# A macaron layer on eight cores: the second down phase block by block, with block 2's residual in it

### Which function is being tuned?

```python
x += 1/2 * gate1 * post1(SwiGLU_1(mod(pre1(x))))
x +=       gateM * postM(W_out [RG-LRU group | HGRN2 group](mod(preM(x)) @ W_in))
x += 1/2 * gate2 * post2(SwiGLU_2(mod(pre2(x))))

def rms_norm(x, w):      # pre and post norms
    return x * rsqrt(mean(x * x) + EPS) * w
def swiglu(h, w_gate, w_up, w_down):
    return (silu(h @ w_gate) * (h @ w_up)) @ w_down   # D_MODEL 1024, D_FF 2816
# RG-LRU: causal conv of 4, gates, linear recurrence over 2048 steps, 512 wide
# HGRN2: 4 heads of 128, chunks of 64: scores, state update, norm, gate
```

### Which lines change?

In the second down phase all eight chunks of block 2 come first, then block 3's; the phase proper has 12 weight visits instead of 8, and four groups of block 3 stay deferred. Block 2's norm is taken in the phase, and its residual adds go into the last two groups of the phase and the entry. Of the next norm's scaled chunks, block 0's go with groups 9 and 10, and block 1's move to the entry and to unit 0. The first unit's f and u stand one down group sooner, and the last deferred group stands behind the second unit's f. Block 3's residual takes two chunks in each of units 1 to 4.

```diff
@@ module level
-SPLIT = PLAIN[:8] + [(dc, 0) for dc in range(4, 8)] + [(dc, 1) for dc in range(4, 8)]
+SPLIT = [(dc, 0) for dc in range(8)] + [(dc, 1) for dc in range(8)]
+TMP_NORM = {7: 8, 8: 7}
-VISITS = (0, 8, 20)
+VISITS = (0, 8, 24)
@@ vector_sum: the last square sum of a block
-        out = k.sumb[which[1]]
-        if which[0] == "own":
+        out = sum_tile(k, p, which)
+        if (p, which) == (1, ("own", 0)):
+            dve.wait_ge(k.pe_down, 24)
+        elif which[0] == "own":
@@ new helpers: two tiles of the mixer's region hold block 2's sum and rstd
+def sum_tile(k, p, which):
+    return k.u.khE[:] if (p, which) == (1, ("own", 0)) else k.sumb[which[1]]
+def rstd_tile(k, r):
+    return k.u.g if r == 8 else k.rstd[r % 2]
@@ scalar_rstd
-    if r >= 2:
-        act.wait_ge(k.dve_tmp, 8 * (r - 1))
+    if r >= 2 and r != 8:
+        act.wait_ge(k.dve_tmp, 72 if r == 9 else 8 * (r - 1))
@@ vector_tmp
+    r = TMP_NORM.get(i // 8, i // 8)
     if i % 8 == 0:
-        dve.wait_ge(k.act_rstd, i // 8 + 1)
+        dve.wait_ge(k.act_rstd, r + 1)
@@ gpsimd_ffn, gpsimd_down: weight visits of the second down phase
-        for dc in range(LAST_B if p == 3 else 0, 8):
+        for dc in range(LAST_B if p == 3 else 0, 12 if p == 1 else 8):
-    dc = v if v < 8 else v - 4
-    groups = 2 * v + 2 if p != 1 or v < 4 else v + 5
+    dc = v % 8
+    groups = 2 * v + 2 if p != 1 else v + 1
@@ tensor_ffn
-        for dc in range(8):
+        for dc in range(12 if p == 1 else 8):
-            for bi in range(1 if p == 1 and dc >= 4 else 2):
-                last = bi == 1 or (p == 1 and dc >= 4)
+            for bi in range(1 if p == 1 else 2):
+                last = bi == 1 or p == 1
...
                     for b in range(2):
                         tensor_sum(k, p, ("next", b), k.pb[b])
+                    if p == 1:
+                        tensor_down_sum(k, 1, 0)
@@ scalar_entry
-    scalar_shifts(k, 3)
-    scalar_down(k, 1, 12)
+    k.n_act.tmp += 8
     scalar_thn(k, 0)
     scalar_lf(k, 0)
-    scalar_shifts(k, 2)
-    scalar_down(k, 1, 13)
+    scalar_down(k, 1, 12)
+    scalar_shifts(k, 1)
     scalar_ub(k, 0)
     scalar_eP(k, 0)
     scalar_eN(k, 0)
+    scalar_down(k, 1, 13)
     scalar_ucb(k, 0)
+    scalar_vtok(k, 0)
+    scalar_shifts(k, 2)
     scalar_down(k, 1, 14)
-    scalar_vtok(k, 0)
-    scalar_rstd(k, k.pb[4], 7, k.pe_dsum)
     scalar_shifts(k, 2)
-    k.n_act.tmp += 16
@@ which scaled chunks of the next norm go with which down group
+def shift_chunks(p, g):
+    if p == 1:
+        return {9: range(0, 4), 10: range(4, 8)}.get(g, ())
+    return range(3 * (g - 10), min(16, 3 * (g - 9))) if g >= 10 else ()
@@ scalar_next_half
         for b in range(2):
             scalar_rstd(k, k.pb[b], 4 * p + 1 + b, k.pe_dsum)
+        if p == 1:
+            scalar_rstd(k, k.pb[4], 7, k.pe_dsum)
...
-        for i in range(3 * (g - first - 1), min(16, 3 * (g - first))):
+        for i in shift_chunks(p, g):
@@ vector_ffn
-                first = 9 if p == 1 else 10
-                for i in range(3 * (g - first), min(16, 3 * (g - first + 1))) if g >= first else ():
+                for i in shift_chunks(p, g):
                     vector_scaled(k, ln, b0 + i // 8, i % 8)
...
+                if p == 1 and g >= 10:
+                    vector_ffn_residual(k, 2, range(0, 1) if g == 10 else range(1, 4))
@@ tensor_prompt (gpsimd_prompt loads the weights in the same new order)
+    tensor_f(k, 0)
     tensor_deferred(k, 0)
-    tensor_down_sum(k, 1, 0)
-    tensor_f(k, 0)
+    tensor_u(k, 0)
     tensor_deferred(k, 1)
-    tensor_u(k, 0)
-    tensor_deferred(k, 2)
...
         if i == 0:
-            tensor_deferred(k, 3)
+            tensor_deferred(k, 2)
         if 0 <= i + 1 < NU:
             tensor_f(k, i + 1)
+        if i == 0:
+            tensor_deferred(k, 3)
@@ scalar_gth, unit 0: its tile held block 2's rstd
+    else:
+        act.wait_ge(k.dve_x, 24)
@@ vector_prompt
-RESIDUAL = {1: ((2, range(4, 6)),), 2: ((2, range(6, 8)), (3, range(0, 1))), 3: ((3, range(1, 4)),),
-            4: ((3, range(4, 8)),)}
+RESIDUAL = {i: ((3, range(2 * i - 2, 2 * i)),) for i in range(1, 5)}
...
         if i == 0:
-            vector_ffn_residual(k, 2, range(3, 4))
+            vector_scaled_next(k, range(14, 16))
@@ vector_entry
-    vector_scaled_next(k, range(9, 12))
-    vector_sum(k, 1, ("own", 1), 4)
-    dve.wait_ge(k.pe_down, 28)
+    vector_ffn_residual(k, 2, range(4, 7))
+    vector_bc(k, 0)
     dve.memset(k.cP, 0.0).then_inc(m["zero"], 1)
     dve.memset(k.hst, 0.0).then_inc(m["zero"], 1)
-    vector_scaled_next(k, range(12, 14))
-    vector_bc(k, 0)
-    vector_sum(k, 1, ("own", 1), 5)
+    vector_sum(k, 1, ("own", 1), 4)
+    vector_ffn_residual(k, 2, range(7, 8))
+    vector_scaled_next(k, range(8, 9))
     dve.wait_ge(m["zero"], 2)
     vector_conv(k, 0)
     vector_khT(k, 0)
-    vector_sum(k, 1, ("own", 1), 6)
+    vector_sum(k, 1, ("own", 1), 5)
+    vector_scaled_next(k, range(9, 11))
     vector_qT(k, 0)
     vector_ktok(k, 0)
-    vector_scaled_next(k, range(14, 16))
-    vector_ffn_residual(k, 2, range(0, 3))
+    vector_sum(k, 1, ("own", 1), 6)
+    vector_scaled_next(k, range(11, 14))
     vector_sum(k, 1, ("own", 1), 7)
```

More of the change, by code:

```diff
@@ L565, in tensor_sum @@
     pe.wait_ge(k.dve_dsum, sums_until(p, which))
-    pe.matmul(bank[:, :], k.ones_d[:], k.sumb[which[1]], start=True, stop=True).then_inc(k.pe_dsum, 1)
+    pe.matmul(bank[:, :], k.ones_d[:], sum_tile(k, p, which), start=True, stop=True).then_inc(k.pe_dsum, 1)
+def sum_tile(k, p, which):
+    return k.u.khE[:] if (p, which) == (1, ("own", 0)) else k.sumb[which[1]]
 def sums_of(p, g):
@@ L586, in scalar_rstd @@
     act.wait_ge(sem or k.pe_sq, summed)
-    if r >= 2:
-        act.wait_ge(k.dve_tmp, 8 * (r - 1))
+    if r >= 2 and r != 8:
+        act.wait_ge(k.dve_tmp, 72 if r == 9 else 8 * (r - 1))
     if F1_NORM <= r < F1_NORM + 2:
         act.wait_ge(k.m["res"], 32)
-    t = k.rstd[r % 2]
+    t = rstd_tile(k, r)
     act.activation(out=t[:], in_=bank[:, :], func=AF.Ln, bias=k.eps[:]).then_inc(k.act_ln, 1)
@@ L623, in vector_tmp @@
     k.n_dve.tmp += 1
+    r = TMP_NORM.get(i // 8, i // 8)
     if i % 8 == 0:
-        dve.wait_ge(k.act_rstd, i // 8 + 1)
+        dve.wait_ge(k.act_rstd, r + 1)
     if i % 2 in k.n_dve.tmp_free:
         dve.wait_ge(*k.n_dve.tmp_free[i % 2])
-    r = i // 8
-    dve.scalar_tensor_tensor(k.tmp[i % 2][:], in0, col, k.rstd[r % len(k.rstd)][:], ALU.mult,
+    dve.scalar_tensor_tensor(k.tmp[i % 2][:], in0, col, rstd_tile(k, r)[:], ALU.mult,
                              ALU.mult).then_inc(k.dve_tmp, 1)
@@ L973, in tensor_deferred @@
 def tensor_deferred(k, d):
-    wd = [tensor_ring(k, ("down", 1, 8 + d, lo)) for lo, hi in DPARTS]
+    wd = [tensor_ring(k, ("down", 1, 12 + d, lo)) for lo, hi in DPARTS]
     tensor_down_group(k, 1, 12 + d, wd, True)
@@ L1127, in scalar_shifts @@
     for i in range(count):
-        scalar_shift(k, 1, k.hT[k.n_act.tmp // 8 % 2], k.n_act.tmp % 8, k.n_act.tmp)
+        scalar_shift(k, 1, k.hT[1], k.n_act.tmp % 8, k.n_act.tmp)
         k.n_act.tmp += 1
 def scalar_entry(k):
-    scalar_shifts(k, 3)
-    scalar_down(k, 1, 12)
+    k.n_act.tmp += 8
     scalar_thn(k, 0)
     scalar_lf(k, 0)
-    scalar_shifts(k, 2)
-    scalar_down(k, 1, 13)
+    scalar_down(k, 1, 12)
+    scalar_shifts(k, 1)
     scalar_ub(k, 0)
@@ L1684, in gpsimd_prompt @@
 def gpsimd_prompt(k):
-    gpsimd_down(k, 1, 8)
     gpsimd_in(k, "f", 0, 12)
-    gpsimd_down(k, 1, 9)
+    gpsimd_down(k, 1, 12)
     gpsimd_in(k, "u", 0, 0)
-    gpsimd_down(k, 1, 10)
+    gpsimd_down(k, 1, 13)
     for i in range(NU + 3):
@@ L1699, in gpsimd_prompt @@
         if i == 0:
-            gpsimd_down(k, 1, 11)
+            gpsimd_down(k, 1, 14)
         if 0 <= i + 1 < NU:
             gpsimd_in(k, "f", i + 1, 12)
+        if i == 0:
+            gpsimd_down(k, 1, 15)
         if 0 <= i < NU:
@@ L2377, in vector_ffn_residual @@
         if c == 0:
-            k.nc.vector.wait_ge(k.act_y, 28 if blk == 2 else 32)
+            k.nc.vector.wait_ge(k.act_y, 24 if blk == 2 else 32)
         vector_residual(k, blk, c, k.yv[blk - 2][:, c, :], k.G[0])
```

### Where does the old version spend its time?

One profiled execution on the slowest core, in us unless ns is written; L12 is line 12 of the kernel. 1 busy time (PEld: TensorE's weight loads), 2 busy tenths in 40 slices (PEclk: granted clock), 3 DMA queues, 4 the chain that ended last, 5 costly groups with the idle time before them and its releaser, 6 DMA issues.

```text
span 1414.2 us, 26141 instructions; the slowest of 8 cores (1408.1 to 1414.2 us)
## 1 busy us (share of the span) xinstructions
PE 1303.5 (92%) x8821; PEld 665.9 (47%) x8821; DVE 682.1 (48%) x1253; ACT 633.7 (45%) x1069; POOL 256.9 (18%) x489
## 2 busy tenths in 40 slices
PE   1799999999999998778998987899999999999997
PEld 0355444444444444334454443344444444444787
DVE  2312112345422247888888888476642345422033
ACT  3311113461121467768988887742223462111122
POOL 2212211112221132111221121111111211121000
PEclk8799999999999999989999998999999999999999
DMA  9978986559997598555786674756975845796112
GB/s 198 150 105 118 177 160 85 70 82 140 141 138 108 75 130 122 74 79 77 100 114 95 94 111 68 101 78 116 201 130 83 122 70 95 161 153 102 27 43 81
DMA packets 91361, 154.63 MB, mean 109 GB/s; under 512 B 10208, under 2 KB 32096, under 8 KB 90080
## 3 DMA queue, kind: packets, MB, share of 16 engines
q0 software_dynamic: 69840, 126.97, 64.2%
q1 hardware_dynamic: 21392, 25.99, 5.9%
HBM read 266.82 MB, written 13.05 MB: 198 GB/s over the span
## 4 chain that ended last, share of the span: by engine, by line
PE 75%; DVE 8%; issue 7%; ACT 6%; DMA 3%; DVEq 0%; ACTq 0%; POOLq 0%
PE pb L896 21%; PE pb L907 21%; PE pb L967 12%; PE pb L789 5%; PE pb L1830 5%; PE pb L1899 3%; DMA ring<-w_ada 3%; DVE tmp L629 2%; PE pb L1887 2%; DVE regC L2490 1%; PE pb L460 1%; DVE regC L2566 1%; ACT regA L607 1%; DVE sg L2422 1%; PE pb L1006 1%
## 5 line engine op out<-in xcount | busy, mean ns | idle before, releaser
L896 PE MATMUL pb<-regA,ring 128*128 128x512 bf16 x1408 | 335.1, 381 | 4.1 <-DVE regA L657 2.7
L907 PE MATMUL pb<-regA,ring 128*128 128x512 bf16 x1408 | 333.6, 380 | 0.3 <-ACT rs L1184 0.3
L1255 DVE TENSOR_TENSOR regC<-sg,pb 128x512 bf16<-128x512 f32 x176 | 120.8, 687 | 390.2 <-PE pb L907 365.1
L1085 ACT ACTIVATE sg<-pb 128x512 f32<-128x512 f32 x176 | 105.0, 597 | 407.2 <-PE pb L896 404.0
L967 PE MATMUL pb<-regC,ring 128*128 128x512 bf16 x1056 | 231.5, 379 | 0.0
L907 PEld LDWEIGHTS pb<-regA,ring 128*128 128x128 bf16 x1408 | 138.0, 98 | 168.1 <-issue 3.2
L896 PEld LDWEIGHTS pb<-regA,ring 128*128 128x128 bf16 x1408 | 131.4, 98 | 153.5 <-issue 8.1
L1830 PE MATMUL pb<-regA,ring 128*128 128x512 bf16 x640 | 157.6, 392 | 2.7 <-ACT sqm L2134 1.4
L967 PEld LDWEIGHTS pb<-regC,ring 128*128 128x128 bf16 x1056 | 102.3, 98 | 121.3
L1830 PEld LDWEIGHTS pb<-regA,ring 128*128 128x128 bf16 x640 | 60.6, 100 | 73.8 <-issue 17.5
L430 POOL DMA_DIRECT2D ring<-w_down x93 | 49.1, 529 | 222.6 <-PE pb L967 123.9
(11 more groups left out here) (276 smaller groups left out, 1551.5 us busy)
## 6 DMA issues: line engine op xcount, KB each, us to landing
ring<-w_in POOLq DMA_DIRECT2D x96, 256.0 KB, 4.8
ring<-w_gate POOLq DMA_DIRECT2D x88, 256.0 KB, 7.1
ring<-w_up POOLq DMA_DIRECT2D x88, 256.0 KB, 6.7
ring<-w_ada POOLq DMA_DIRECT2D x72, 256.0 KB, 7.2
ring<-w_down POOLq DMA_DIRECT2D x62, 256.0 KB, 5.3
ring<-w_out POOLq DMA_DIRECT2D x40, 256.0 KB, 4.7
xT_sb<-xT SPq DMA_DIRECT2D x4, 2048.0 KB, 14.0
ring<-w_down POOLq DMA_DIRECT2D x31, 192.0 KB, 5.5
```

The costliest lines, as they stand in the source:

```text
L896: mm = pe.matmul(pg[:], wg[:, c, :], k.hT[bi][:, c, :], start=(c == 0), stop=(c == 7))
L907: mm = pe.matmul(pu[:], wu[:, c, :], k.hT[bi][:, c, :], start=(c == 0), stop=(c == 7))
L1085: act.activation(out=k.sg[n % 2][:], in_=k.pb[n % 2][:], func=AF.Silu).then_inc(k.act_silu, 1)
L1255: dve.tensor_tensor(k.actT[bi][:, j, :], k.sg[n % 2][:], k.pb[2 + n % 2][:], ALU.mult).then_inc(k.dve_act, 1)
```

### What were the times without the change?

| | us |
|---|---|
| median of 3 runs | 1415.53 (1414.05 to 1415.7) |
| profiled execution, its own time | 1415.41 |
| its span, slowest core (all cores 1408.1 to 1414.2) | 1414.2 |
| PE busy | 1303.5 (92%) |
| DVE busy | 682.1 (48%) |
| ACT busy | 633.7 (45%) |
| w_down loads, issue to landing | 5.3 median |

### What was expected?

The prediction saw the bound pass from TensorE to a chain over three engines, through VectorE's residual pairs in the units. It summed 4.7 + 1 + 3 - 5.8 = +2.9 us and predicted 1418.5 us, range 1411.5 to 1426.

### What happened to the run time?

Run time stayed within half a per cent, up by 0.37%.

| | before | changed |
|---|---|---|
| median, us (14 runs each) | 1415.42 | 1419.30 |
| ratio to the kernel before | | 1.0037 (95% interval 1.0027 to 1.0048) |

The change makes the kernel slower, by 3.9 us between the medians. In 3 of the 14 executions before and in 1 of those of the changed kernel the cores of a die ran at a lower granted clock and took longer; the ratio leaves these out, and the medians of the others, 1414.46 and 1419.19 us, lie 4.7 us apart. The ratio by itself stands for 5.2 us (3.8 to 6.8). The prediction was 1418.5 us with a range of 1411.5 to 1426.

The account below looks back on a forecast made before the run.

Parts of the forecast that it names:

- The first state products slip by one group, +4.7 us: Unit 0's entry: a down group that stood ahead of wa now stands behind it, delaying the first state products 4.7 us.
- The prediction's count of that work: VectorE ahead of unit 0's convolution: 5.4, 5.0, 4.4, 1.2, 0.7, 1.5 and 0.8 us, from 520.2 to about 534.
- the 520.2 that is named: Time in us from which the prediction counts VectorE's work, beginning with 5.4 us for the tenth group.
- the stated end of 534: VectorE's entry work, through block 1's first scaled chunk, ends about 534 us; ScalarE's copy of u then ends near 535.4.
- The last sum waits for the deferred group, +1: Unit 0's entry: the last sum waits for the deferred group directly ahead of the first state products, adding 1 us.
- rstd and two shifts precede Sb, +3: ScalarE before the first o product: rstd waits for two scaled chunks, two shifts precede Sb, adding 3 us.
- Four pairs less on the chain, -5.8: Units 2 to 4: four VectorE residual pairs of 1.46 us each leave the chain, saving 5.8 us.
- No stall for the weights: Second down phase: single-block visits need about 150 GB/s, rows show 144 to 158, so no stall is added.

### Why was the prediction right, and where its terms fell short?

**The main cause.** The change makes the first unit of the mixer late by more than the lighter units give back. From the start of the second down phase to the first o product the kernel took 96.17 us before and 107.37 after (mean over the cores), 11.2 us more; from the first to the last o product it took 320.83 and then 313.36, 7.5 us less. Two orders make the entry late. With the deferred down groups put back in their places the changed kernel took 1.0004 times the kernel before instead of 1.0037; with Sb ahead of block 3's rstd and shifts 1.0000; with both 0.9966 (1409.89 us against 1414.61 on that chip). The two gains of 0.33% and 0.37% add up to the 0.71% of both. So the block-wise phase with the residual in it is worth having, and the order of its entry costs more than it brings.

**"The first state products slip by one group, +4.7 us": right in mechanism, short in size.** The claim was that v and wa wait for VectorE, which does block 2's residual pairs ahead of the convolution, and that the down groups which had filled that time now stand behind wa. The first d product came 7.3 us later. Of these, 4.9 went when the groups were put back, which is one group. The other 2.4 were not in the sum: the prediction left wa where it was, and on core 2 wa ran 81.65 us after the start of the phase instead of 79.12. With the groups back this part stays (88.51 us to the first d against 86.12), so it is VectorE's longer work and not TensorE's order.

The prediction's count of that work holds in its items and fails in its start. The items add up to 19.0 us, and the trace has them at 19.0: from 515.59 to 534.56 us on core 2. But 19.0 us from the 520.2 that is named would end at 539.2; the stated end of 534 goes with about 515, where the kernel before has a sum of the same kind (515.18). That is 54.4 us after the start of its phase, and in the changed kernel the work began 56.2 us after it, 1.8 us later. The copy of u ended at 535.9, not 535.4, in an execution whose phase had begun 1.3 us sooner.

**The wait of f was missed.** TensorE stood 3.24 us before f of unit 0, until the last shift of block 0's chunks; ScalarE does four of them behind the tenth group's square. The prediction had f start at once. In the changed kernel this cost next to nothing, since v waits for ScalarE's copy of u, which VectorE sets: v began 76.7 to 76.9 us after the start of the phase on all eight cores, whether f and the group behind it had taken 6.5 us together or, as on cores 4 and 7, 9.3 and 9.4. It counts once VectorE is out of the way: with the convolution ahead of the last residual pair v waited for nothing, and the first d product was still 3.5 us late on the cores where f ran at its usual 1.89 us.

**"The last sum waits for the deferred group, +1" and "rstd and two shifts precede Sb, +3": right together, not in their shares.** From the first d to the first o product the changed kernel needs 14.0 us instead of 10.05, so 3.9 against the predicted 4, and the wait at o rose from 3.25 to 6.03 us. Putting Sb ahead of rstd and shifts alone brought the stretch to 9.05 us and the wait to 1.03. So this order holds 4.9 us by itself, more than the change had added, and nothing is left for the sum. ScalarE's wait ahead of rstd ended with VectorE's scaled chunks, 3.48 us, and not with the sum. With the groups back, where the last deferred group is no longer directly ahead of d, the stretch was not 1 us shorter but 14.5 us.

**"Four pairs less on the chain, -5.8": right.** With four pairs narrowed to 8 of their 512 columns in the kernel before, first to last o fell by 6.1 us, and the kernel's time by 4.1 (2.4 to 5.8). In the changed kernel the same stretch fell by 7.5, of which some 1.4 are not explained by the pairs; single cores differ by as much (317.0 to 321.1 before).

**"No stall for the weights": right.** With only the block-wise phase in the kernel before, the first d product came after 86.00 us against 86.12, at a DMA share of up to 1.07 with TensorE full. The page of the changed kernel counts 5.8 MB more read from HBM (272.59 against 266.82) for 2.9 MB more moved (157.51 against 154.63). The Trainium skill, "DMA: Bandwidth & Descriptors", section Specifications, puts the limit of HBM for one core near 358 GB/s. Worked out as an estimate, 151 GB/s of bf16 weights, whose f32 sources are twice as large, are read at 302 GB/s, which lies under that; the trace agrees in that no wait for the ring shows.

**The sum.** Predicted 4.7 + 1 + 3 - 5.8 = +2.9; by the stages 7.3 + 3.9 - 7.5 = +3.7; measured +3.9 between the medians, and 3.8 to 6.8 by the ratio's interval, so against the ratio's 5.2 some 1.5 us are not placed by the stages of the one traced execution. The entry was 2.5 us short (8.7 for 11.2) and the relief 1.7 us short (5.8 for 7.5). The two misses partly cancel, so that the forecast came as near as it did is in part luck.

**What stays open.** With the convolution ahead of the last residual pair, v no longer waited and the first o product came 2.6 us sooner in the mean (1.2 to 3.8 by core), but that kernel took 1419.89 us, ratio 1.0027 (1.0005 to 1.0049). Its interval does not tell a gain of 2.6 us from none. With both repairs the entry is still 1.9 us longer than in the kernel before, and no run took VectorE's longer work out of it.

### What carries over to other kernels?

Work that fills an engine's wait must be placed ahead of the instruction that waits, not behind it: here, moving f and u one group sooner brought nothing, as VectorE set the start of v, and moved 4.7 us of filler past the wait. In an in-order queue, look at what stands between a released input and the operation that the critical engine waits for. Here block 3's rstd and two shifts ahead of Sb cost as much as a whole down group, and putting them behind it brought the first o product 5.0 us sooner and the kernel 0.37%. When work is pulled ahead of a chain's head to lighten its body, price both ends: one pair costs and saves the same 1.46 us, so the gain lies only in what was idle.

The Trainium skill, "Trainium Architecture — The Big Picture", section What this means for kernel authors, says that the engines are independent processors, and that a matmul on TensorE holds up a copy on VectorE only where a semaphore stands between them. The traces agree for TensorE and ScalarE: TensorE stood 2.56 us before v until ScalarE's copy of u, and that copy stood in ScalarE's own order behind the shift of a chunk needed by nobody yet, for which ScalarE itself had waited 6.39 us for VectorE.

### What did the runs show of the hardware?

A short wait can slow what follows it, and the same wait does not always do so. At the entry of the changed kernel TensorE waits 3.25 us before f on every core, and up to 2.57 us before v. On cores 0 to 3 and 5 f took its usual 1.89 us and the 32 matmuls of v took 3.3 to 3.6 us instead of 1.95. On cores 4, 6 and 7 it was f that took 2.6 to 3.6 us, with 6.0 to 6.2 us instead of 4.9 for the group behind it, and v ran in 1.95. On core 5 of the changed kernel with Sb put ahead of rstd neither was slow, though both waits were as long (3.25 and 2.57 us):

```profile
536.38 1.95 PE L1912 MATMUL pb<-ring,regA 128*128 128x128 bf16 x32 [2.57 <-ACT regC L2224]
```

Nor did the slow v of the changed kernel cost its length: the first d product came after 93.4 to 93.6 us on the cores with it and after 93.2 on the others. On core 2 the granted clock was 0.83 of full in the 10 us with v and 0.66 in those with the 6.03 us wait, with 1.00 between them. In clock levels, that is time spent at 1.2 instead of 2.4 GHz:

```profile
530.00:540.00 10.00, 7.39 (x51) 4.96 (x52) 8.08 (x16) 4.36 (x9) 1.58 (x3) 0.83 0.95 130
540.00:550.00 10.00, 9.95 (x50) 4.70 (x50) 5.50 (x9) 3.62 (x7) 3.17 (x6) 1.00 0.80 101
550.00:560.00 10.00, 8.40 (x47) 3.83 (x47) 5.79 (x16) 8.95 (x13) 2.11 (x4) 1.00 1.04 158
```

These are windows of the changed kernel's core 2. The second surprise is how little the doubled weight stream did: in the first 20 us of the phase the ring moved 136 GB/s instead of 67, at a DMA share of 0.98 instead of 0.51, and TensorE was busy 19.89 us of 20 instead of 20.00.
